# A hybrid decoder layer on eight cores: the gated recurrence at three dense groups a tile, with 2 KB state runs

**Trace summary.** How to read it: one execution, slowest core, us unless ns; L and a number is a source line. 1 busy time by engine, 2 the same in 40 slices (tenths; PEclk the granted TensorE clock), 3 DMA queues, 4 the chain that set the end, 5 groups by cost and what they waited for, 6 DMA issues and landing times.

```text
span 1644.7 us, 29750 instructions; the slowest of 8 cores (1627.2 to 1644.7 us)
## 1 busy us (share of the span) xinstructions
PE 1561.0 (95%) x10436; PEld 917.3 (56%) x10436; DVE 631.0 (38%) x1104; ACT 546.1 (33%) x1131; POOL 226.0 (14%) x319
## 2 busy tenths in 40 slices
PE   3999999899897979999999999999999999999997
PEld 2555544455564557765555566666666666665443
DVE  2664532585542255545523342222222222222253
ACT  3555653573542245453323321111111111111222
POOL 0001000354342001111111000101010101101000
PEclk9999999999998999999999999999999999999999
DMA  8934532548868658879886344444443434446762
GB/s 206 271 83 70 86 53 47 104 113 147 157 139 196 116 131 146 153 136 161 173 157 106 54 103 66 71 65 71 65 73 63 74 61 75 80 78 112 176 231 102
DMA packets 94588, 188.18 MB, mean 114 GB/s; under 512 B 12368, under 2 KB 56656, under 8 KB 89680
## 3 DMA queue, kind: packets, MB, share of 16 engines
q0 software_dynamic: 39824, 118.51, 44.5%
q1 hardware_dynamic: 54624, 67.79, 13.4%
HBM read 278.86 MB, written 22.54 MB: 183 GB/s over the span
## 4 chain that ended last, share of the span: by engine, by line
PE 79%; DMA 8%; ACT 4%; DVE 4%; issue 3%; SPq 1%; POOL 0%; DVEq 0%; ACTq 0%; POOLq 0%
PE dps L649 75%; DMA hgrn_s<-S0f 3%; DMA wu<-wt 2%; DMA xt<-x 1%; DMA xr<-x 1%; DMA S0f<-shgrn 1%; ACT xs L952 1%; DVE fb L1255 1%; DMA xm<-mem 0%; PE aav L649 0%; PE asc L649 0%; PE sav L649 0%; SPq L1651 0%; PE tp L681 0%; PE ssc L808 0%
## 5 line engine op out<-in xcount | busy, mean ns | idle before, releaser
L649 PE MATMUL dps<-hT,wu 128*128 128x384 bf16 (+2 forms) x5376 | 930.9, 329 | 4.6 <-DVE ufp_s L1367 1.7
L649 PEld LDWEIGHTS dps<-hT,wu 128*128 128x128 bf16 x5376 | 517.5, 98 | 358.3 <-issue 18.8
L1149 ACT ACTIVATE gt<-dps,cols 128x384 f32<-128x384 f32 x144 | 83.7, 581 | 464.3 <-PE dps L649 464.3
L1566 POOL DMA_DIRECT2D wu<-wt x136 | 74.5, 550 | 895.1 <-PE dps L649 807.0
L1493 DVE SCALAR_TENSOR_TENSOR tt<-gt,dps 128x384 f32<-128x384 f32 x96 | 53.3, 555 | 262.5 <-PE dps L649 262.5
L649 PE MATMUL dps<-wu,merged 128*128 128x512 bf16 x576 | 124.6, 379 | 1.7 <-DVE xr L1502 1.7
L649 PEld LDWEIGHTS dps<-wu,merged 128*128 128x128 bf16 x576 | 56.3, 98 | 69.8 <-issue 2.1
L1491 DVE SCALAR_TENSOR_TENSOR acc<-gt,dps 128x384 f32<-128x384 f32 x48 | 26.6, 555 | 145.5 <-PE dps L649 145.5
L649 PE MATMUL dps<-wu,hT 128*128 128x512 bf16 x288 | 69.5, 397 | 3.6 <-DVE hT L1242 2.1
L649 PE MATMUL dps<-aconv,wu 128*128 128x384 bf16 x384 | 70.3, 326 | 0.0
L649 PE MATMUL dps<-ob,wu 128*128 128x384 bf16 x384 | 70.3, 326 | 0.0
(11 more groups left out here) (197 smaller groups left out, 1548.0 us busy)
## 6 DMA issues: line engine op xcount, KB each, us to landing
wu<-wt POOLq DMA_DIRECT2D x136, 512.0 KB, 6.4
wu<-w_proj POOLq DMA_DIRECT2D x48, 256.0 KB, 6.1
xt<-x SPq DMA_DIRECT2D x9, 1024.0 KB, 10.1
xr<-x SPq DMA_DIRECT2D x9, 1024.0 KB, 9.8
xt<-xprev SPq DMA_DIRECT2D x8, 1024.0 KB, 6.1
S0f<-shgrn SPq DMA_DIRECT2D x32, 256.0 KB, 3.5
hgrn_s<-S0f SPq DMA_DIRECT2D x32, 256.0 KB, 3.9
wu<-w_kv POOLq DMA_DIRECT2D x16, 512.0 KB, 7.6
```

The source lines that it names most:

```text
L649: ins = e.matmul(out=out, lhsT=l, rhs=r, start=(i == 0), stop=(i == n - 1))
L1149: e.activation(out=gt[n % 2], in_=dps[bank_of[d_no[s]]][:, 0:384], func=AF.Tanh, scale=0.5, bias=cols[:, C_BGATE + i * 16 + f:C_BGATE + i ...
L1566: e.dma_start(out=view, in_=src).then_inc(sem, 16)
```

**Old kernel.**

- median of 3 runs: 1643.47 us
- profiled execution, its own time: 1646.36 us
- span of its slowest core (core 4): 1644.7 us
- spans of the 8 cores: 1627.2 to 1644.7 us
- TensorE busy: 1561.0 us, 95%
- VectorE, ScalarE, GpSimd busy: 631.0, 546.1, 226.0 us
- steps of the two recurrences (first and last of the state's operations): 285.5 to 520.9 us
- store of a state, from issue to landing (32 of 256 KB): median 3.9 us
- load of a state: median 3.5 us
- `vmk` on GpSimd, median of 32: 1567 ns

**Computes.**

```python
f = lb + (1.0 - lb) * sigmoid(hf)              # forget gate, k = 1 - f
b = cumsum(log f)                              # inside a chunk
A = einsum('nhtk,nhtsk,nhsk->nhts', qc, decay, kc)
o = einsum('nhts,nhsv->nhtv', A, vc) + einsum('nhtk,nhkv->nhtv', qc * exp(b), S)
S_new = exp(bC)[..., None] * S + einsum('nhsk,nhsv->nhkv', kc * exp(bC - b), vc)
...
o = rmsnorm(o, g_hgrn_norm)
```

**Modification.**

- `put_core` places one prompt tile behind every third dense group instead of every second, and two sample sequences to a tile, for both halves of the heads. Before, the first half had its first eight sequences at every second group and then two in three, the second half all sixteen at every second group.
- The 9 groups of the second values (`V`, 1) stood in a row ahead of the forget groups of heads 4 to 7; now they stand among those of heads 4 to 6. The number of dense groups in this part is 33 as before.
- The squares of the sample tile's output are a step of their own (`RS`), one dense group ahead of its norm `R`.
- `vmk` is made by `tensor_tensor` with a broadcast mask instead of `tensor_scalar`.
- The states lie in HBM as 2 x 16 x 128 x 512 instead of 16 x 8 x 128 x 128, so that a partition's four heads are one run of 2 KB instead of four of 512 B; the host rearranges them. The prompt's final state likewise, and it is stored after sequence 15 of a half instead of after sequence 10.

```diff
-    shg_d = din("shgrn", (NSEQ, 8, P, P))
+    shg_d = din("shgrn", (2, NSEQ, P, 4 * P))
-    hgp_d = dout("hgrn_p", (8, P, P))
+    hgp_d = dout("hgrn_p", (2, P, 4 * P))
-    hgs_d = dout("hgrn_s", (NSEQ, 8, P, P))
+    hgs_d = dout("hgrn_s", (2, NSEQ, P, 4 * P))
 ...
         for i in range(2):
             put("PV", 1, 2 * j + i)
 
-    def put_core(hb, s0, seq_slots):
+    def put_core(hb, s0):
 
         after(s0, "A", hb, 8)
         after(s0 + 1, "O", hb, 8)
         for n in range(8):
-            after(s0 + 2 + 2 * n, "A", hb, n)
+            after(s0 + 2 + 3 * n, "A", hb, n)
             if n > 0:
-                after(s0 + 2 + 2 * n, "O", hb, n - 1)
-            after(s0 + 2 + 2 * n, "U", hb, n)
+                after(s0 + 2 + 3 * n, "O", hb, n - 1)
+            after(s0 + 2 + 3 * n, "U", hb, n)
             if n > 0:
-                after(s0 + 3 + 2 * n, "R", hb, n - 1)
-        after(s0 + 18, "O", hb, 7)
-        after(s0 + 18, "Z", hb)
-        after(s0 + 19, "R", hb, 7)
-        for q, s in enumerate(seq_slots):
-            after(s0 + s - 2, "L", hb, q)
-            after(s0 + s, "X", hb, q)
-        after(s0 + seq_slots[-1] + 1, "R", hb, 8)
+                after(s0 + 3 + 3 * n, "R", hb, n - 1)
+            for i in range(2):
+                after(s0 + 1 + 3 * n + i, "L", hb, 2 * n + i)
+                after(s0 + 3 + 3 * n + i, "X", hb, 2 * n + i)
+        after(s0 + 26, "O", hb, 7)
+        after(s0 + 26, "Z", hb)
+        after(s0 + 27, "R", hb, 7)
+        after(s0 + 28, "RS", hb)
+        after(s0 + 29, "R", hb, 8)
+        return s0 + 29
 
     duo = len(dense)
-    put_core(0, len(dense) + 2, [3 + 2 * q for q in range(8)] + [18, 19, 21, 22, 24, 25, 27, 28])
-    for j in range(9):
-        put("V", 1, j)
-    for h in range(4, 9):
+    put_core(0, len(dense) + 2)
+    for h in range(4, 8):
         for b in range(3):
-            if h < 8:
-                put_f(h, b)
-            if h > 4:
-                put("Q", h - 1, b)
-    core = [3 + 2 * q for q in range(8)] + [18 + 2 * q for q in range(8)]
-    put_core(1, len(dense) + 2, core)
-    after(len(dense) + 2 + core[-1] + 2, "CL")
+            put_f(h, b)
+            if h < 7:
+                put("V", 1, 3 * (h - 4) + b)
+            else:
+                put("Q", 6, b)
+        for b in range(3):
+            if h != 6:
+                put("Q", h, b)
+    core_end = put_core(1, len(dense) + 2)
+    after(core_end + 2, "CL")
 ...
             elif kind == "O" and s[2] < 8:
                 e.wait_ge(O_pe, tile_no(s[1], s[2]) + 1)
                 square(po, 9 * s[1] + s[2])
+            elif kind == "RS":
+                e.wait_ge(X_pe, NSEQ * (s[1] + 1))
+                square(pos, 9 * s[1] + 8)
             elif kind == "R":
                 n = 9 * s[1] + s[2]
-                if s[2] == 8:
-                    e.wait_ge(X_pe, NSEQ * (s[1] + 1))
-                    square(pos, n)
                 e.wait_ge(R_pe, n + 1)
 
                 if n > 0:
 ...
                 e.wait_ge(v_act, 9 * hb + 9)
                 if nq >= 2:
                     e.wait_ge(X_pe, nq - 1)
-                e.tensor_scalar(out=vmk[q % 2], in0=vN[hb][:, 8, :], scalar1=consts[:, K_SEL + q:K_SEL + q + 1], scalar2=None, op0=ALU.mult).then_inc(L_pool, 1)
+                e.tensor_tensor(out=vmk[q % 2], in0=vN[hb][:, 8, :], in1=consts[:, K_SEL + q:K_SEL + q + 1].to_broadcast([P, 512]), op=ALU.mult).then_inc(L_pool, 1)
 ...
-        st_d = lambda d, nq: d[nq % NSEQ, nq // NSEQ * 4:nq // NSEQ * 4 + 4].rearrange("h k v -> k h v")
+        st_d = lambda d, nq: d[nq // NSEQ, nq % NSEQ]
+        flat = lambda t: t.rearrange("k h v -> k (h v)")
         e.wait_ge(pu_pe, 8)
         for nq in range(3):
-            e.dma_start(out=S0f[nq % 4], in_=st_d(shg_d, nq)).then_inc(S0f_in[nq % 4], 16)
+            e.dma_start(out=flat(S0f[nq % 4]), in_=st_d(shg_d, nq)).then_inc(S0f_in[nq % 4], 16)
         for s in steps:
             if s[0] == "X":
                 nq = NSEQ * s[1] + s[2]
                 if nq + 3 < 2 * NSEQ:
                     if nq >= 1:
                         e.wait_ge(S0f_out[(nq - 1) % 4], 16 * ((nq - 1) // 4 + 1))
-                    e.dma_start(out=S0f[(nq + 3) % 4], in_=st_d(shg_d, nq + 3)).then_inc(S0f_in[(nq + 3) % 4], 16)
+                    e.dma_start(out=flat(S0f[(nq + 3) % 4]), in_=st_d(shg_d, nq + 3)).then_inc(S0f_in[(nq + 3) % 4], 16)
                 e.wait_ge(X_pool, nq + 1)
-                e.dma_start(out=st_d(hgs_d, nq), in_=S0f[nq % 4]).then_inc(S0f_out[nq % 4], 16)
-                if nq % NSEQ == 10:
+                e.dma_start(out=st_d(hgs_d, nq), in_=flat(S0f[nq % 4])).then_inc(S0f_out[nq % 4], 16)
+                if nq % NSEQ == 15:
                     hb = nq // NSEQ
                     e.wait_ge(Z_act, 4 * hb + 4)
-                    e.dma_start(out=hgp_d[4 * hb:4 * hb + 4].rearrange("h k v -> k h v"), in_=W[0][:, 4 * hb:4 * hb + 4, :]).then_inc(hgp_out, 16)
+                    e.dma_start(out=hgp_d[hb], in_=flat(W[0][:, 4 * hb:4 * hb + 4, :])).then_inc(hgp_out, 16)
 ...
-            "shgrn": np.ascontiguousarray(np.asarray(inp["state_hgrn"])[0, c * NSEQ:(c + 1) * NSEQ]),
+            "shgrn": np.ascontiguousarray(np.asarray(inp["state_hgrn"])[0, c * NSEQ:(c + 1) * NSEQ].reshape(NSEQ, 2, 4, P, P).transpose(1, 0, 3, 2, 4)).reshape(2, NSEQ, P, 4 * P),
```

More of the change, by code:

```diff
@@ L1877, in assemble @@
         conv_s[0, c * NSEQ:(c + 1) * NSEQ, 22:30] = np.asarray(r["conv_sn"]).reshape(1024, NSEQ, LS).transpose(1, 2, 0)
-        hg_s[0, c * NSEQ:(c + 1) * NSEQ] = r["hgrn_s"]
+        hg_s[0, c * NSEQ:(c + 1) * NSEQ] = np.asarray(r["hgrn_s"]).reshape(2, NSEQ, P, 4, P).transpose(1, 0, 3, 2, 4).reshape(NSEQ, 8, P, P)
         if hf == 1:
             conv_p[0, b] = np.asarray(r["conv_p"])[:, 2:32].T
-            hg_p[0, b] = r["hgrn_p"]
+            hg_p[0, b] = np.asarray(r["hgrn_p"]).reshape(2, P, 4, P).transpose(0, 2, 1, 3).reshape(8, P, P)
         else:
```

**After the run.** Run time stayed within half a per cent, down by 0.31%.

The changed kernel took 1637.93 us (median of 9 executions) beside 1643.81 us for the kernel before; the ratio is 0.9969 with a 95% interval from 0.9954 to 0.9984. That is a gain of about 5 us, a third of the 15 us forecast, and within 2%.

The account below looks back on a forecast made before the run. TensorE was taken to bound the kernel, its matmuls unchanged; 17 us of waits removed plus 2 us of clock, less some 4 us of new waits, made 15 us of gain: 1628 us, range 1614 to 1643 us.

Parts of the forecast that it names:

- The new waits: In the recurrences: early sequences closer together in the first, forget groups keeping ScalarE and VectorE busy; some 4 us lost.
- The way to the other side: Sequences and the tile's update taking turns in bank pu: about 1.2 us at each of 16 tiles, about 1648 us.
- The wait on the cast state S0b: TensorE's wait for a late-reloaded state in the recurrence; 2 KB runs, a quarter of the packets, would end it: 6.8 us.
- A third dense group takes two thirds of the waits on ob and W: Wider tile spacing gives norm and state update time before the next tile; 6 us off waits of 5.8 and 3.4 us.
- The squares a group ahead: Squares of the sample tile's output made one dense group earlier; about 3 of 3.9 us of waits gone.
- the mask: The masking that makes vmk, off the path but for 2.2 us of waits, of which 1 us was counted as gain.
- Two microseconds of clock: TensorE's clock of 0.91 in the 40 us from 480 us recovers with the idle time gone: 2 us back.

**Why the gain was a third of the forecast.**

The main cause is that the change moved a wait instead of ending it. The forecast was 1628 us: 17 us of TensorE's waits taken away, 2 us of clock back, less 4 us of new waits. Measured were 1637.93 us and a ratio of 0.9969 (0.9954 to 0.9984); that this lies inside the stated range, which reached up to the time of the kernel before, does not make the sum right. In the mean of the eight cores the change took 12.7 us of waits away and brought 11.2 us of a new one: TensorE waiting for the bank `pu` until VectorE had added the sequence before into its state (1.7 us before, 12.9 us after, 11 to 13 waits of about 1.1 us on every core).

- *The new waits, put at 4 us from busy engines.* This is the step that failed: the new wait alone was 11.2 us. VectorE was not too busy: in one stretch of core 4 it stood idle for 3.25 us before the multiply that stood ahead of the add. ScalarE was busy, as the prediction said, but that reached TensorE by the order of steps: the tile's norm stands ahead of the sequence in a slot, its multiply waits for ScalarE, and ScalarE first makes a forget gate's four activations. In the kernel before the add ran as late (2.1 us after its matmuls in the mean, 1.95 us after the change), but a tile's output, waiting for the multiply, stood between the sequence and the next user of `pu`. With the sequence put ahead of the norm in the changed kernel, and nothing else, the wait fell to 4.2 us and the kernel took 1632.95 us, beside 1649.4 us that the kernel before took then, a ratio of 0.9904 (0.9868 to 0.9939). With the state runs of 512 B put back instead, the wait stayed at 12.8 us, so transfers do not make it. VectorE kept the list order: in the stretch of core 4 the add could have run from 343.2 us and ran at 347.04 us, behind the multiply. The Trainium skill says the same of the engine (PSUM — Partial Sum Buffer, section Engine vs sequencer instructions): "ScalarE/VectorE/GpSimdE queues are strict FIFO." The trace agrees, with an add that was ready and ran some 3.9 us later.
- *The way to the other side.* The prediction named the bank `pu` as the strongest danger, with about 1.2 us at each of 16 tiles. It came, a little smaller, 1.1 us about 12 times, between the two sequences rather than between a sequence and the tile's update. It was named as a danger and left out of the sum.
- *The wait on the cast state S0b, to vanish with 2 KB runs: 6.8 us.* Mis-sized twice. The 6.8 us were those of one core; the mean of eight was 3.0 us. And it did not vanish: 2.4 us after. The medians of the state's transfers moved little (3.4 to 4.2 us on the eight cores before, 3.2 to 4.4 us after); what fell is the longest one, from 19.8 to 10.0 us on core 4. The Trainium skill (DMA: Bandwidth & Descriptors, section Specifications) puts the smallest transfer for line rate at 512 B; the medians agree with that, and the longest transfers got shorter all the same, as did the shortest (2.3 or 2.4 us before, 2.0 us after on every core). With 2 KB runs alone the kernel before took 0.9961 of its time (0.9942 to 0.998), and with 512 B runs put back into the changed kernel its ratio was 1.0016 (0.9987 to 1.0046): the runs are worth 0.4 to 0.5%, though the mean wait on S0b fell by only 1.2 us in the one case and 4.3 us in the other, which is less than that.
- *A third dense group takes two thirds of the waits on ob and W: 6 us.* Right in sum, though not in its parts: that on ob went whole (5.8 us), that on W hardly (3.4 to 3.0 us). With the old slots and the rest of the change they were 2.6 and 6.2 us, so the third group by itself took 5.8 us of the two.
- *The squares a group ahead, 3 us, and the mask, 1 us.* The squares gave 3.3 us, as said. The wait on `vmk`, of which 1 us was counted, went whole (2.6 us); with the old slots and the rest of the change it was 0.5 us, so most of that is the mask, whose instruction takes 1041 ns instead of 1567.
- *Two microseconds of clock.* They did not come: over the whole span the granted clock was 0.991 in the mean of the eight cores before and 0.990 after. The 0.91 that the forecast read from 480 to 520 us was that of one core, core 4; it has 0.96 there after, and core 0, the slowest then, went from 0.96 to 0.91.

What stays open: how much of the missing time the wait for the add cost. The sequence put ahead of the norm helped the kernel before as well, where that wait was 1.7 us with and without it (ratio 0.9924, 0.9905 to 0.9944); there the waits on S0b, the squares and W got shorter, and no run isolated how. Measured against that, the changed kernel with the same exchange is hardly faster (0.9904, and the intervals overlap), with 14.5 us of waits for 18.0. So the forecast gain is not shown to have been there but for this one wait. The spans also fell by more than the listed waits: the exchange took 6.2 us off the waits of the changed kernel and 10.3 us off its mean span. Another 3.3 us of that is TensorE's busy time over the whole span (1553.4 us to 1550.1 us in the mean of the cores), and no run isolated why; the clock over a whole core was 0.990 and 0.991.

**What to carry to other kernels.**

Where every engine walks one list, spreading steps over more slots does not help a step that stands behind another one's wait in its own slot: look at what each in-order engine was standing at when an operand was ready, and put the work that frees a shared buffer ahead of the work that waits for a third engine. Price a new spacing by following the next user of each single buffer, not only by the waits that it removes: an add that is as late as ever starts to cost when that user moves nearer. And read a wait that depends on transfers on all cores, not on the slowest one alone.

**What the runs showed of the hardware.**

- With the states in runs of 2 KB instead of 512 B, and nothing else changed in the kernel before, the longest load or store of a state of 256 KB took 8.7 to 15.4 us on the eight cores instead of 14.2 to 21.3 us, and the shortest 2.0 us on every core instead of 2.3 or 2.4 us. The medians did not fall (3.6 to 4.2 us for 3.4 to 4.2 us).
- On GpSimd the same masking of 128x512 bf16 took 1041 ns (median) as `tensor_tensor` with a broadcast mask and 1567 ns as `tensor_scalar`.
